# The narrow experts: eight gathered at a time, gate and up a pair ahead of down, token shares from a scaled selection transposed

**Profile.** One profiled execution on the slowest core, in us unless ns is written; L12 is line 12 of the kernel. 1 busy time (PEld: TensorE's weight loads), 2 busy tenths in 40 slices (PEclk: granted clock), 3 DMA queues, 4 the chain that ended last, 5 costly groups with the idle time before them and its releaser, 6 DMA issues.

```text
span 1544.2 us, 16129 instructions
## 1 busy us (share of the span) xinstructions
PE 1434.0 (93%) x6724; PEld 817.3 (53%) x6724; DVE 542.5 (35%) x1077; ACT 335.5 (22%) x732; POOL 147.8 (10%) x103
## 2 busy tenths in 40 slices
PE   5999999799899999889989998999988998999995
PEld 3686884354377788445436444444335764444432
DVE  2591245523564124543251233221104453211113
ACT  4103231321211323132123132111112343111101
POOL 1008820000002920000000000000000000000000
PEclk9999999899899999989989998999998999999998
DMA  9996343999667641499937637999999433899995
GB/s 378 413 384 253 132 197 117 378 397 428 236 241 295 251 164 55 152 384 396 428 165 244 246 115 293 421 428 427 427 428 387 178 143 138 325 429 426 428 427 230
DMA packets 36587, 462.55 MB, mean 300 GB/s; under 512 B 4088, under 2 KB 6408, under 8 KB 8184
## 3 DMA queue, kind: packets, MB, share of 16 engines
q1 hardware_dynamic: 33824, 448.91, 71.3%
q0 software_dynamic: 1648, 10.39, 1.7%
q10 hardware_dynamic: 1032, 2.10, 0.7%
HBM read 458.24 MB, written 3.15 MB: 299 GB/s over the span
## 4 chain that ended last, share of the span: by engine, by line
PE 85%; DMA 6%; DVE 5%; ACT 1%; issue 1%; SPq 0%; DVEq 0%
PE work L837 20%; PE work L645 13%; PE work L889 10%; PE work L628 8%; PE acc L645 7%; PE acc L628 5%; PE work L792 5%; DMA ring<-in_stream 4%; PE acc L871 3%; PE work L637 3%; DMA early<-in_stream 2%; PE work L1347 2%; PE acc L1491 2%; PE work L1138 1%; PE acc L1160 1%
## 5 line engine op out<-in xcount | busy, mean ns | idle before, releaser
L837 PE MATMUL work<-ring,area 128*64 128x512 f32 x896 | 204.0, 600 | 5.7 <-DMA ring<-in_stream 5.7
L837 PEld LDWEIGHTS work<-ring,area 128*64 128x64 f32 x896 | 64.6, 138 | 130.2 <-issue 119.2
L645 PE MATMUL work<-ht_sb,ring 128*128 128x256 f32 x576 | 126.5, 380 | 0.0
L645 PEld LDWEIGHTS work<-ht_sb,ring 128*128 128x128 f32 x576 | 108.9, 190 | 17.2 <-issue 1.9
L645 PE MATMUL acc<-ht_sb,ring 128*128 128x256 f32 x512 | 114.0, 381 | 0.0
L2561 DVE SCALAR_TENSOR_TENSOR area<-area,comb_slot,work 128x256 f32<-128x256 f32 (+1 forms) x32 | 19.6, 613 | 266.0 <-ACT area L1768 266.0
L645 PEld LDWEIGHTS acc<-ht_sb,ring 128*128 128x128 f32 x512 | 96.1, 190 | 14.8 <-issue 2.0
L2581 DVE TENSOR_TENSOR area_r<-work,area_r 128x512 fp32r<-128x512 f32 x64 | 44.3, 692 | 137.6 <-ACT area_r L1779 109.7
L837 PE MATMUL work<-area 128*64 128x512 f32 x384 | 87.4, 599 | 2.5 <-DMA area<-in_stream 2.5
L889 PE MATMUL work<-ring,area 128*64 128x512 f32 x384 | 87.1, 597 | 0.0
L628 PE MATMUL work<-ring,ht_sb 128*128 128x512 f32 (+1 forms) x192 | 80.8, 583 | 6.3 <-DMA ring<-in_stream 4.2
(11 more groups left out here) (358 smaller groups left out, 1921.1 us busy)
## 6 DMA issues: line engine op xcount, KB each, us to landing
ring<-in_stream SPq DMA_DIRECT2D x138, 2048.0 KB, 12.6
area<-in_stream SPq DMA_DIRECT2D x46, 2048.0 KB, 13.7
cst<-in_stream SPq DMA_DIRECT2D x14, 2048.0 KB, 18.3
early<-in_stream SPq DMA_DIRECT2D x14, 2048.0 KB, 22.7
ln_sb<-in_ln_vecs POOLq DMA_DIRECT2D x8, 1024.0 KB, 11.7
rel_rows<-mt_sb ACTq DMA_DIRECT2D x1, 2048.0 KB
cst<-in_consts POOLq DMA_DIRECT2D x1, 1209.0 KB, 16.5
x_sb<-in_x SPq DMA_DIRECT2D x1, 1024.0 KB, 10.8
```

The costliest lines, as they stand in the source:

```text
L645: ins = pe.matmul(dst, w[:, k, c0:c0 + n], src[:, k0 + k, :], start=k == 0, stop=k == ks - 1)
L837: ins = pe.matmul(banks[half][e * CAP:(e + 1) * CAP, :], tokens[:, k, at:at + CAP], w[:, kk, e, half * W:(half + 1) * W], start=k == 0, st ...
```

**Old kernel.**

| What | Value |
| --- | --- |
| Time, median of 3 runs | 1547.0 us (1542.73 to 1547.14) |
| Profiled execution, its own time | 1545.96 us |
| Its span | 1544.2 us |
| TensorE matmuls busy | 1434.0 us (93%) |
| VectorE busy | 542.5 us (35%) |
| ScalarE busy | 335.5 us (22%) |
| HBM over the span | 299 GB/s |
| Chain that ended last | PE 85%, DMA 6%, DVE 5% |

**Task.**

```python
def _moe(h, w_router, router_bias, w_gate, w_up, w_down):
    t = h.reshape(b * s, d)
    scores = jax.nn.sigmoid((t @ w_router).astype(jnp.float32))
    ...
    _, idx = lax.top_k(jnp.where(in_group, sel, -jnp.inf), TOP_K)
    top_s = jnp.take_along_axis(scores, idx, axis=-1)
    gate = top_s / jnp.sum(top_s, -1, keepdims=True)
    combine = jnp.sum(jax.nn.one_hot(idx, N_EXPERTS, dtype=jnp.float32) * gate[..., None], 1)
    hg = jnp.einsum('td,edf->tef', t, w_gate)
    hu = jnp.einsum('td,edf->tef', t, w_up)
    act = jax.nn.silu(hg) * hu * combine[..., None].astype(t.dtype)
    y = jnp.einsum('tef,efd->td', act, w_down)
    return y.reshape(b, s, d)
```

**Modification.** The narrow experts get functions of their own. The tokens of eight experts are gathered by one product of 512 columns in place of two of 256, in two rounds of eight blocks. The gate and up products of a pair come before the down products of the pair before it, with the transposes of the earlier pair in their midst, and the order of the weight transfers follows. The share of each place is no longer a product: VectorE multiplies the selection by the shares, TensorE transposes that in place of the bare selection, and VectorE takes from the result both the 0/1 matrix (greater than zero) and the share (sum of the row). SiLU results and products have two buffers.

```diff
+def up_slot(p, q):
+    return q if p == 0 else 3 * p - 1 + q
+def down_slot(p):
+    return min(3 * p + 4, 3 * PAIRS - 1)
...
+        XG_8 = cut(2048, KD, 8 * CAP)
+        ACTS_2, SILU_2 = ([area[:, o + 256 * i:o + 256 * (i + 1)] for i in range(2)] for o in (6656, 6144))
+        SCALED_SEL = cut(9728, TT, 4 * CAP)
...
+            def scatter_pair(number, p, n):
+                before_pairs = PAIRS * number
+                pe.wait_ge(y_lo_ready, 2 * (before_pairs + p) + n + 1)
+                for t in range(TT):
+                    for part in (Y_HI, Y_LO):
+                        ins = pe.matmul(acc[2 * n + t][:, :], BACK[:, p, t * P:(t + 1) * P], part[:, n, :],
+                                        start=p == 0 and part is Y_HI, stop=p == PAIRS - 1 and part is Y_LO)
+                    if p == PAIRS - 1:
+                        ins.then_inc(acc_filled, 1)
...
+            def moe_narrow(number):
+                fc, ks = F_1 // P, KD * P // F_1
+                s0, before_pairs = SLOTS[MOE_NAMES[number]], PAIRS * number
+                counts()
+                pe.wait_ge(late_drained, len(ADA_LATE) * (number + 1))
+                wait_acc_free()
+                gather_banks = [[work[2], work[3], work[1], acc[1], acc[2], acc[3], work[2], work[3]],
+                                [work[1], work[0], work[2], work[3], work[1], work[2], work[3], work[1]]]
+                def wait_token_block(r, k):
+                    done = xg_by_dve if k % 2 else xg_by_act
+                    pe.wait_ge(done, 8 * number + 4 * r + k // 2 + 1)
+                def gather(r, k, parts=range(4)):
+                    bank = gather_banks[r][k]
+                    for n in parts:
+                        x_part, t = (X_HI, X_LO)[n // 2], n % 2
+                        if r == 0 and n == 3:
+                            pe.wait_ge(x_lo_ready, TT * (number + 1))
+                        ins = pe.matmul(bank[:, :], x_part[:, t, k * P:(k + 1) * P], SEL[:, t, r * 8 * CAP:(r + 1) * 8 * CAP],
+                                        start=n == 0, stop=n == 3)
+                    if n == 3:
+                        ins.then_inc(gathered, 1)
+                def gather_ahead(r):
+                    pe.wait_ge(sel_ready, 4 * number + 2 * r + 2)
+                    if r == 0:
+                        pe.wait_ge(x_hi_ready, TT * (number + 1))
+                        pe.wait_ge(x_lo_ready, TT * number + 1)
+                        for k in range(3):
+                            if k == 2:
+                                pe.wait_ge(counts_read, number + 1)
+                            gather(0, k, range(3))
+                        for k in range(3):
+                            gather(0, k, range(3, 4))
+                        gather(0, 3)
+                        return
+                    pe.wait_ge(act_ready, before_pairs + 4)
+                    gather(1, 0)
+                    pe.wait_ge(comb_slot_ready, 4 * number + 3)
+                    gather(1, 1)
+                    for n in range(2):
+                        pe.wait_ge(y_lo_ready, 2 * (before_pairs + 2) + n + 1)
+                        gather(1, 2 + n)
+                    wait_token_block(1, 1)
+                def gather_next(r, k):
+                    if r or k >= 6:
+                        wait_token_block(r, {4: 0, 5: 2, 6: 3, 7: 4}[k] if r else k - 6)
+                    gather(r, k)
+                def spread_places(b, bank):
+                    pe.wait_ge(sel_scaled, 4 * number + b + 1)
+                    for i in range(2):
+                        for t in range(TT):
+                            ins = pe.transpose(bank[:, i * T + t * P:i * T + (t + 1) * P],
+                                               SCALED_SEL[:, t, i * 2 * CAP:(i + 1) * 2 * CAP], ident)
+                    ins.then_inc(place_spread, 1)
+                def flip_act(p):
+                    pe.wait_ge(act_ready, before_pairs + p + 1)
+                    for f in range(fc):
+                        ins = pe.transpose(work[p % 2][:, f * P:(f + 1) * P], ACTS_2[p % 2][:, f * P:(f + 1) * P], ident)
+                    ins.then_inc(act_flipped, 1)
+                def up(p):
+                    bank, r = work[p % 2], p // 4
+                    if p % 4 == 0:
+                        gather_ahead(r)
+                    if p >= 2:
+                        pe.wait_ge(act_t_ready, before_pairs + p - 1)
+                        if p % 2 == 0:
+                            pe.wait_ge(comb_slot_ready, 4 * number + p // 2 + 1)
+                    elif p == 1:
+                        pe.wait_ge(comb_slot_ready, 4 * number + 1)
+                    for q in range(fc):
+                        s = s0 + up_slot(p, q)
+                        pe.wait_ge(slot_loaded[RING_BANK[s]], 16 * nth_round(s))
+                        w = slot(s)[:, :].rearrange("p (k e n) -> p k e n", k=ks, e=2)
+                        for kk in range(ks):
+                            k = q * ks + kk
+                            if p % 4 == 0:
+                                wait_token_block(r, k)
+                            if p == 0 and k == 6:
+                                spread_places(0, work[1])
+                            if p and k == (6 if p == 4 else 4):
+                                if p == 4:
+                                    wait_token_block(1, 7)
+                                flip_act(p - 1)
+                            for e in range(2):
+                                at = (p % 4 * 2 + e) * CAP
+                                ins = pe.matmul(bank[e * CAP:(e + 1) * CAP, :], XG_8[:, k, at:at + CAP], w[:, kk, e, :],
+                                                start=k == 0, stop=k == KD - 1)
+                            if p % 4 == 0 and k < 4:
+                                gather_next(r, 4 + k)
+                        ins.then_inc(slot_used[RING_BANK[s]], 1)
+                def down(p):
+                    pe.wait_ge(act_t_ready, before_pairs + p + 1)
+                    if p % 2 == 0 and p < PAIRS - 2:
+                        spread_places(p // 2 + 1, work[0])
+                    s = s0 + down_slot(p)
+                    pe.wait_ge(slot_loaded[RING_BANK[s]], 16 * nth_round(s))
+                    w = slot(s)[:, :].rearrange("p (f e n) -> p f e n", f=2, e=2)
+                    for n in range(2):
+                        for f in range(fc):
+                            for e in range(2):
+                                ins = pe.matmul(work[2 + n][e * CAP:(e + 1) * CAP, :],
+                                                ACTT[:, f * P + e * CAP:f * P + (e + 1) * CAP],
+                                                w[:, f, e, n * W:(n + 1) * W], start=f == 0, stop=f == fc - 1)
+                        if n == 0:
+                            ins.then_inc(half_summed, 1)
+                    ins.then_inc(slot_used[RING_BANK[s]], 1)
+                up(0)
+                for p in range(PAIRS):
+                    if p < PAIRS - 1:
+                        up(p + 1)
+                    else:
+                        flip_act(p)
+                    if p == 4:
+                        pe.wait_ge(overflow_ready, C.seen(overflow_ready))
+                        over = pe.value_load(overflow[0:1, 0:1], min_val=0, max_val=1)
+                    if p:
+                        for n in range(2):
+                            scatter_pair(number, p - 1, n)
+                    down(p)
+                with pe.If(over == 1):
+                    all_tokens(number, fc)
+                for n in range(2):
+                    scatter_pair(number, PAIRS - 1, n)
+                acc_groups[0] += 1
...
+                def gate(p):
+                    act.wait_ge(*slot_free(s0 + up_slot(p, fc - 1)))
+                    act.activation(SILU_2[p % 2], work[p % 2][:, 0:F_1], ACT.Silu).then_inc(silu_ready, 1)
+                for k in range(0, KD, 2):
+                    take_gathered(0, k)
+                gate(0)
+                for p in range(PAIRS):
+                    if p == 3:
+                        for k in range(0, KD, 2):
+                            take_gathered(1, k)
+                    act.wait_ge(act_flipped, before_pairs + p + 1)
+                    act.activation(ACTT[:, 0:F_1], work[p % 2][:, 0:F_1], ACT.Copy).then_inc(act_t_ready, 1)
+                    if p < PAIRS - 1:
+                        gate(p + 1)
+                    if p == 4:
+                        act.wait_ge(overflow_ready, C.seen(overflow_ready))
+                        over = act.value_load(overflow[0:1, 0:1], min_val=0, max_val=1)
+                    for n in range(2):
+                        act.wait_ge(y_scaled, 2 * (before_pairs + p) + n + 1)
+                        act.activation(Y_HI[:, n, :], work[2 + n][:, :], ACT.Copy).then_inc(y_hi_ready, 1)
...
+                def scaled(b):
+                    dve.wait_ge(sel_ready, 4 * number + b + 1)
```

(168 more changed lines are left out.)

157 lines of the change are left out of this document (75 added, 82 removed).

**Estimate beforehand.** The prediction took TensorE's work to bound the narrow stage, the weight stream close behind. Gains of 3.5 us less losses of 2.3 us gave 1.2 us per layer, 2.4 us for two: 1544.5 us, range 1537 to 1551.5.

**Effect.** Change in run time: +0.42%.

The changed kernel takes 1552.13 us (median of 19 runs, 1549.35 to 1555.1), the kernel before 1545.5 us beside it (19 runs, 1539.44 to 1548.78). The ratio is 1.0042, 95% interval 1.0035 to 1.0048: slower by about 6.6 us.

What follows compares the result with a forecast made beforehand.

Steps and rivals of the forecast that it cites:

- gains of 3.5 us: Per layer in the narrow stage: share products gone 1.9 us, wider gathers 0.9 us, wait before first transposes 0.96 us.
- losses of 2.3 us: Per layer: second selection for first gather 0.69 us, adding pair six 1.3 us, second round of gathers perhaps 0.3 us.
- moving gate and up a pair ahead: Mid-stage in the narrow stage: can only remove waits, and there are hardly any to remove; no size given.
- less what is lost by switching among other products: Gathers standing among other products: an unsized deduction from the 0.9 us gain per layer of wider gathers.
- the wider gathers: Narrow stage: 64 gathers of 512 columns for 128 of 256, 14.9 against 15.8 us, gaining 0.9 us per layer.
- The 0.124 us per narrow gather: Price of a 256-column gather in the kernel before, from sixteen taking 1.98 us (356.40 to 358.38).
- the share products: Narrow stage: products for the shares go, 1.41 us for twelve plus an estimated third for four, 1.9 us per layer.
- The 0.96 us wait ahead of the first place transposes: TensorE's wait before the first transposes in the narrow stage should go, gaining 0.96 us per layer.
- The head: Start of the narrow stage: the first gather needs two selections in place of one, losing 0.69 us per layer.
- The adding of the last pair but one: End of the stage: adding pair six directly follows its down products, an estimated 1.3 us of new wait per layer.
- the second round of gathers: Narrow stage: meets the same scaling, splitting and copy chain as adding pair six, losing perhaps 0.3 us per layer.
- The rival in the forecast: Longer dependence at the head: TensorE waits 3 us more per layer, lower clock, 1552 us; slower by over 0.3%: chance 0.13.

**Why the prediction was wrong.**

The forecast was 1544.5 us, no change that counts, from gains of 3.5 us and losses of 2.3 us per layer. Measured were 1552.13 us against 1545.5, a ratio of 1.0042 (1.0035 to 1.0048).

**The main cause: gate and up products lost their unbroken run.** They work on tiles of 128*64; transposes and gathers work on 128*128. A visit of 128*128 products among the others, in and out again, costs TensorE about 0.3 us, and by the timelines there are 26 of them in each narrow stage in place of 12: within the runs of gate and up stand seven pairs' transposes, eight gathered blocks and a set of place transposes, where three breaks stood before, and at the ends of runs there is one visit more. 14 more make about 4.2 us per layer. With the gathers and all but the first pair's transposes taken out of the runs, and all else of the change kept, a stage has 12 visits again and is 3.8 and 4.1 us shorter in the two layers; the kernel took 1540.11 us, a ratio of 0.9977 (0.9964 to 0.9991) to the kernel before: the slowdown became a gain. Each move alone helps: 1546.74 us with the transposes moved, 1544.91 us with the gathers whole; of the 5.7 us that the two narrow stages had grown, they take back 2.9 and 4.6 us. That the width is to blame and not the interruption shows in a run with the transposes made, as ordinary products, on 64-column tiles at the same place: the two halves of the run took 6.96 us beside the transposes' own 0.44, as an unbroken run does, where 128-wide transposes made it 7.12 and 0.37. Nor is it that they are transposes: gathered blocks, which are ordinary products, cost about 0.33 us each within such a run.

The Trainium skill, page "TensorEngine Tiling (Array Packing)", section Key Properties, says that changing the tiling mode drains TensorE. The trace fits this and puts a size to it, 0.30 us for one more break per pair, 7.79 against 7.49 us; what it shows is the price and the late weight load, not the draining itself.

**The step that failed** is the sentence that moving gate and up a pair ahead could only remove waits, with the gathers' gain taken "less what is lost by switching among other products" and no price worked out for that loss: gains of 1.9, 0.9 and 0.96 us make 3.8, and taking 3.5 left 0.3 us for it, against some 4 us measured. The order of products was taken as free as long as TensorE is never idle. The rows could have told: in the kernel before, the first two gathers behind a gate and up run, from 356.40 us on, took 0.34 us where later pairs took 0.23.

```profile
356.74 0.40 PE L792 MATMUL work<-ht_sb_r,xn_sb_r 128*128 128x256 f32 x2
356.97 0.40 PE L792 MATMUL work<-ht_sb_r,area_r 128*128 128x256 f32 x2
...
358.14 0.40 PE L792 MATMUL work<-ht_sb_r,xn_sb_r 128*128 128x256 f32 x2
```

**Mis-sized: the wider gathers.** Forecast 0.9 us per layer. In a row, a gather of 512 columns takes 0.23 us, two of 256 columns 0.234 us (twelve in 1.40 us, 356.74 to 358.14), so 64 against 128 give 0.3 us. The 0.124 us per narrow gather in the forecast had the entry from gate and up in it.

**Right: the share products.** Forecast 1.9 us per layer, measured 1.88. The 0.96 us wait ahead of the first place transposes went, as forecast.

**Right in kind, too high in size: the waits at the ends.** The head was forecast at 0.69 us more and took 0.67 (1.79 against 1.12). The adding of the last pair but one was forecast at 1.3 us of wait and got 0.84; the second round of gathers, forecast at 0.3, shows none. These waits, 1.5 us per layer, are still there in the kernel with whole runs, which is nevertheless faster than before.

**Luck in the rest of the sum.** With the visits at 12 again, the two stages are 1.2 and 1.0 us shorter than before the change, close to the forecast's net gain of 1.2 us per layer. That is in part luck: the gathers gave 0.6 us less than forecast, and the waits cost 0.8 us less.

**The rival in the forecast** put slower at 1552 us, by waits for the gathered blocks and a lower clock. The time is near, the reason is not: the rows show no wait for gathered blocks in either layer, in mid-stage the granted clock is 1.00, and at the head it was at 0.50 for 4.1 and 5.1 us from the first gather on, less than in the kernel before (6.1 and 6.0 us).

**What stays open.** The two stages account for 5.7 us of the 6.6. The rest lies in stretches with unchanged code, which differ from profile to profile by as much as 2.8 us (250.8 to 253.6 us between the two narrow stages). This spread goes with the clock: where that stretch took 253.2 to 253.6 us, the granted clock was at 0.50 for 19.9 to 20.2 us of it, where it took 250.8 to 251.0 us, for 15.8 to 16.0 us. Two of these stretches, first of the changed kernel, then of the one with one more break per pair (length, busy time by engine, granted clock, DMA share, GB/s):

```profile
413.13:666.36 253.23, 233.04 (x1116) 172.06 (x1114) 123.38 (x241) 58.94 (x142) 58.20 (x33) 0.96 0.50 193
416.15:667.10 250.95, 231.68 (x1115) 171.64 (x1114) 123.30 (x241) 59.00 (x142) 58.26 (x33) 0.97 0.50 194
```

Why the clock is down longer in some executions isn't shown. The same spread may be why the whole time of the kernel with one more break per pair, 1551.82 us, doesn't show the 5.4 us that its two stages are longer; no run settles that.

**What to carry to other kernels.**

On TensorE, keep products of one tile shape together, and put small work that must go between others next to work of its own shape. When a change reorders products on an engine that is never idle, price each group from start to start in its new place: busy time counts the loss as work, and here it grew by 6.1 us with 160 matmuls fewer. Wider gathers paid little here: one of 512 columns took as long as two of 256 (0.23 against 0.234 us).

**What the runs showed of the hardware.**

A change of tile width between 128*64 and 128*128 costs about 0.3 us per visit in this kernel's float32 work, without an idle row: the weight load starts with its matmul (330.33 us both; within 0.003 us at all 101 such changes) where it starts 0.22 us ahead between products of one width (344.49 and 344.71 us). The same two transposes cost 0.14 us between 128-wide products and 0.5 us (7.49 less 6.97) within a 64-wide run.
